# Chunked recurrence: the output scores are copied by ScalarE and masked by GpSimd, in place of a masked copy by VectorE

### Which function is being tuned?

```python
def wkv_scan(r, decay, k, v, a_vec, b_vec, s0, reverse):
    def step(s, inp):
        r_t, w_t, k_t, v_t, a_t, b_t = inp
        sa = jnp.einsum('bhvk,bhk->bhv', s, a_t)
        s = s * w_t[:, :, None, :] + sa[..., None] * b_t[:, :, None, :] + v_t[..., None] * k_t[:, :, None, :]
        return s, jnp.einsum('bhvk,bhk->bhv', s, r_t)
    ...
    s_final, ys = lax.scan(step, s0, xs, reverse=reverse)
    return jnp.swapaxes(ys, 0, 1), s_final
```

### What was edited?

`lower` of VectorE, which multiplied the output scores in PSUM by a mask and wrote them to SBUF (eight operations of 128x256 a pair), goes. ScalarE now copies them unmasked in `chunk_evict`, one operation of 128x256 for each bank right behind the two copies of that bank, and that last copy sets the bank free. GpSimd masks them in place in SBUF, one operation of 128x1024 for a direction, behind the two `chunk_strict` of the pair and ahead of the `decay` of the next round. TensorE's `outputs` waits for that.

```diff
+        def chunk_lower(pool, u, d, c, img, first):
+            if img:
+                if later(pool, f"free.A{u}.3"):
+                    pool.wait_ge(*at(f"free.A{u}.3"))
+                low = SC[u // 2 % 2][d][:, :, CH:2 * CH]
+                did(G_, pool.tensor_tensor(low, low, MD[:, d, CH:2 * CH].unsqueeze(1).to_broadcast([P, 16, CH]), ALU.mult).then_inc(pool_done, 1), f"lo{u}")
...
@@ chunk_evict
-                    if not img:
-                        marks[f"free.A{u}.{b4}"] = (A_, count[A_])
+                    if img:
+                        if u >= 4 and later(act, f"Z{u - 4}.1"):
+                            act.wait_ge(*at(f"Z{u - 4}.1"))
+                        did(A_, act.activation(odd(sc[:, 8 * g:8 * g + 8, :], q)[:, :, CH:2 * CH], t[:, :, CH:2 * CH], ACT.Copy).then_inc(scalar_done, 1))
+                    marks[f"free.A{u}.{b4}"] = (A_, count[A_])
...
@@ wkv_pool, behind chunk_strict
+                for un in pair:
+                    chunk_lower(pool, *un)
...
@@ wkv_vector
-            def lower(u, d, c, img, first, groups=(0, 1)):
...
-                    did(V, dve.tensor_tensor(odd(sc[:, 8 * g:8 * g + 8, :], q)[:, :, CH:2 * CH], t[:, :, CH:2 * CH],
-                                             MD[:, d, CH:2 * CH].unsqueeze(1).to_broadcast([P, 4, CH]), ALU.mult).then_inc(vector_done, 1), f"free.A{u}.{b4}")
...
                 if after:
                     chunk_writers(dve, *after[1])
-                    lower(*after[0], (0,))
                 update(now, 4, 1)
-                if after:
-                    lower(*after[0], (1,))
-                if after:
-                    lower(*after[1], (0,))
                 update(now, 5, 0)
                 if after:
-                    lower(*after[1], (1,))
                     chunk_begin(dve, *after[0])
...
@@ wkv_tensor, outputs
-                        if later(pe, f"free.A{u}.{2 * g + q}"):
-                            pe.wait_ge(*at(f"free.A{u}.{2 * g + q}"))
+                        if later(pe, f"lo{u}"):
+                            pe.wait_ge(*at(f"lo{u}"))
```

### Where does the old version spend its time?

The page is one execution under the profiler, slowest core; times in us unless marked ns, Lnnn a source line. Parts: engine busy times, 40 slices in busy tenths (PEclk is TensorE's granted clock), DMA queues, the critical chain, the costliest instruction groups (busy, mean ns, idle before and its releaser), DMA issues.

```text
span 3503.9 us, 63851 instructions
## 1 busy us (share of the span) xinstructions
PE 3295.4 (94%) x28640; PEld 2162.2 (62%) x28640; DVE 1428.4 (41%) x2203; ACT 1163.8 (33%) x2220; POOL 363.0 (10%) x294
## 2 busy tenths in 40 slices
PE   9999999999899988888898888899999999999998
PEld 6665444335457588886442332557788876778886
DVE  3341000024651378785410001467643445764343
ACT  3330111113451477764200001355332324533231
POOL 0010000000200275653100000010000001000000
PEclk8989999999899999999999999999999999999999
DMA  9268999985543434335399999411423212142320
GB/s 374 92 233 320 398 366 381 383 338 193 178 168 116 125 87 102 80 82 195 120 375 421 421 407 421 191 59 55 144 96 96 84 33 66 55 144 96 96 84 24
DMA packets 340209, 674.78 MB, mean 193 GB/s; under 512 B 156616, under 2 KB 248904, under 8 KB 284640
## 3 DMA queue, kind: packets, MB, share of 16 engines
q1 hardware_dynamic: 328048, 633.14, 49.7%
q0 software_dynamic: 5264, 18.68, 1.5%
q10 hardware_dynamic: 6624, 18.88, 1.4%
HBM read 636.04 MB, written 34.60 MB: 191 GB/s over the span
## 4 chain that ended last, share of the span: by engine, by line
PE 78%; DVE 8%; DMA 8%; ACT 2%; POOL 2%; issue 1%; SPq 0%; ACTq 0%; DVEq 0%; POOLq 0%
PE ps L1179 15%; PE ps L1190 5%; DMA ring<-in_moe_wu 4%; PE ps L3586 3%; PE ps L684 3%; PE ps L3585 3%; PE ps L3584 3%; PE ps L685 3%; PE ps L686 3%; PE ps L3603 3%; PE ps L3601 3%; PE ps L3602 3%; PE ps L1710 2%; PE ps L1735 2%; DMA ring<-in_moe_wg 2%; PE ps L768 2%
## 5 line engine op out<-in xcount | busy, mean ns | idle before, releaser
L1179 PE MATMUL ps<-ring,H 128*64 128x512 f32 x2016 | 480.4, 601 | 39.9 <-DMA ring<-in_moe_wu 31.0
L1311 DVE TENSOR_TENSOR scr<-ps,scr 128x512 f32<-128x512 f32 x32 | 22.1, 692 | 885.4 <-PE ps L1179 885.4
L1179 PEld LDWEIGHTS ps<-ring,H 128*64 128x64 f32 x2016 | 148.5, 137 | 326.2 <-issue 241.7
L1179 PE MATMUL ps<-ring,scr 128*64 128x512 f32 x1016 | 244.6, 600 | 30.1 <-DMA ring<-in_moe_wd 26.0
L3566 DVE TENSOR_TENSOR ring_rounded<-ring,scr_rounded 128x2048 fp32r<-128x2048 f32 x64 | 146.7, 2292 | 215.0 <-ACT scr_rounded L3559 214.6
L3586 PE MATMUL ps<-scr_rounded 128*128 128x512 f32 x512 | 203.4, 397 | 0.0
L3601 PE MATMUL ps<-scr_rounded,ring_rounded 128*128 128x512 f32 x512 | 201.6, 394 | 1.7 <-DVE ring_rounded L3566 1.7
L3603 PE MATMUL ps<-scr_rounded 128*128 128x512 f32 x512 | 202.9, 396 | 0.0
L3585 PE MATMUL ps<-H_rounded,scr_rounded 128*128 128x512 f32 x512 | 202.2, 395 | 0.0
L3559 ACT ACTIVATE scr_rounded<-ring 128x2048 fp32r<-128x2048 f32 x64 | 122.1, 1908 | 241.1 <-PE ps L3603 241.1
L3584 PE MATMUL ps<-scr_rounded,ring_rounded 128*128 128x512 f32 x512 | 200.5, 392 | 0.0
(11 more groups left out here) (548 smaller groups left out, 6676.4 us busy)
## 6 DMA issues: line engine op xcount, KB each, us to landing
ring<-in_moe_wu SPq DMA_DIRECT2D x128, 1024.0 KB, 9.4
ring<-in_moe_wd SPq DMA_DIRECT2D x127, 1024.0 KB, 9.7
ring<-in_moe_wg SPq DMA_DIRECT2D x124, 1024.0 KB, 9.6
ring<-in_mlp_w SPq DMA_DIRECT2D x64, 1024.0 KB, 5.3
ring<-in_ada_w SPq DMA_DIRECT2D x48, 1024.0 KB, 9.8
ring<-in_w_in SPq DMA_DIRECT2D x14, 1024.0 KB, 5.3
ring<-in_w_out SPq DMA_DIRECT2D x8, 1024.0 KB, 5.3
st_lw<-scr POOLq DMA_DIRECT2D x16, 384.0 KB, 3.5
```

The lines of the kernel that those rows point to most:

```text
L1179: ins = pe.matmul(bx[64 * n:64 * n + 64, :], stat_x(k), w[:, k % 4, :], start=k == 0, stop=k == KT - 1)
```

### What were the times without the change?

| what | value |
|---|---|
| median of three runs | 3510.4 us |
| the profiled execution's own time | 3505.71 us |
| its span in the profile | 3503.9 us |
| mean granted TensorE clock, share of full speed | 0.977 |
| busy in the whole span: PE, DVE, ACT, POOL | 3295.4, 1428.4, 1163.8, 363.0 us |
| busy in the 80 us from 1400 to 1480 (image steps): PE, DVE, ACT, POOL | 69.92, 61.97, 56.06, 47.57 us |
| the masked copies L2339 | 64, first at 1321.5, last at 1583.8 us; median 416 ns |
| the score copies L2144 into the same tiles | 96, median 377 to 378 ns |

### What did the forecast say?

The prediction took one dependent loop over TensorE, ScalarE and VectorE as the bound, with ScalarE late at a step's end and no engine full. It summed 16 + 4 - 6 = +14 us to 3525 us, range 3512 to 3540.

### What happened to the run time?

Slower: a run takes 0.70% more time than it did.

The kernel takes 3532.5 us (median of seven runs, 3523.8 to 3536.8), the kernel before 3506.6 us (seven runs, 3494.2 to 3518.1). The ratio is 1.0070 with a 95% interval of 1.0056 to 1.0083: slower by 20 to 29 us, 24.5 us at the middle. The profiled execution's own time is 3534.44 us, its span 3532.6 us.

A forecast was written before the change was run, and what follows sets the result against it.

The forecast's parts named there:

- 16 us for ScalarE's added copies: End of each image step: eight more ScalarE copies, 2.8 us, about 2.05 us reaching TensorE's L2510; 16 us over eight steps.
- 4 us for GpSimd's masks: Ahead of the decay: two masks need 3.8 us in a 3.67 us slot; late masks and decay cost 4 us in all.
- 6 us for a wait of TensorE that goes: TensorE's 6.2 us of waits for PSUM banks held by the removed VectorE operations come back, as ScalarE frees banks earlier.
- the half us that was charged: Each image step: late masks and a late decay together should cost about half a us.
- The strongest way to the other side: Longer ScalarE stretch hides behind TensorE's products and read of the old state; only the bank-wait gain is left, about 3504 us.

### Why the prediction had the direction right and the parts wrong

The kernel became 24.5 us slower (ratio 1.0070, interval 1.0056 to 1.0083). The prediction said 14 us slower, as 16 us for ScalarE's added copies, plus 4 us for GpSimd's masks, less 6 us for a wait of TensorE that goes. Direction and range held, the weights did not: GpSimd's term was some 18 us too low and the net of ScalarE's copies, 16 - 6, some 5 us too high. That the sum stayed in the range is partly luck, as these errors offset each other.

**The main cause is GpSimd's two output-score masks ahead of the decay.** Added alone to the kernel before, they cost 22 us (ratio 1.0062, interval 1.0041 to 1.0084). Left out of the changed kernel, they leave it at 3509.6 us, 1.0015 of the kernel before. The mechanism is the one that the prediction gave 4 us: GpSimd had 3.7 us of idle time ahead of the decay of the state, the two masks take 4.7 to 5.7 us, the decay comes late, and VectorE, which waits for it, holds up TensorE. VectorE's waits for the decay rose from 3.8 to 18.6 us. One step of the changed kernel shows the chain (start, length, idle before): the decay L2247 ends at 1433.11, VectorE's L2185 starts behind it after 3.47 us idle, and the factor L2429 of TensorE starts right behind VectorE's transposition (done at 1435.92) after 2.89 us idle.

```profile
1431.21 1.90 POOL L2247 TENSOR_TENSOR scr<-scr 128x1024 f32<-128x1024 f32 x1
...
1433.21 0.69 DVE L2185 SCALAR_TENSOR_TENSOR scr<-H,scr 128x512 f32<-128x512 f32 x1 [3.47 <-POOL scr L2247]
...
1435.21 0.71 DVE L2352 STREAM_TRANSPOSE scr<-scr 128x512 f32<-128x512 f32 x1
...
1436.03 0.69 PE L2429 MATMUL ps<-scr,ring 64*64 64x64 f32 x32 [2.89 <-issue]
```

Over the image steps TensorE's idle time ahead of the factors for which the profile names no other engine rose from 6.4 to 19.0 us. That TensorE waited for the masked scores themselves is ruled out: none of its waits in the changed kernel is for an output mask.

Three things were mis-sized in that term.

- A mask was priced at 1.91 us, the length of the decay, as the decay has the same 128x1024 elements. It takes 2.35 us undisturbed and up to 3.3 us beside a scan of VectorE that began first. The masks of 512 elements were the better measure: 1.27 us each, and twice that is 2.54. The decay's second operand is repeated along its innermost dimension and a mask's isn't; whether that is what makes the decay short wasn't tried. The Trainium skill (GPSIMD Engine Reference, 3.1, "Elementwise — side-by-side cycle accounting") gives about 2.6 cycles an element for an operation with two inputs; 1,024 elements at the 1.2 GHz that it states are an estimate of 2.2 us. The 2.35 us measured are close to it; the decay, with two inputs as well, ran below it in 1.91 us.
- The overflow was nearly 2 us a step (5.63 less 3.66), not the 0.15 us by which 3.8 us exceed 3.67, and not the half us that was charged. The steps without a fall of TensorE's clock show it: 39.8 us with the masks and 37.96 us without, so 1.85 us a step and 13 us in seven. That most of the cost begins only where the idle time ends shows with one mask in place of two: most steps stay at 37.9 to 38.0 us, and the kernel takes 3515.6 us.
- Seven steps sum to 282.8 us with the masks and to 263.0 us without, 19.8 us. At 1.85 us a step the overflow leaves some 7 us of that. About 5.4 us of them lie in two steps in which GpSimd has hardly any idle time ahead of the decay, 0.27 and 1.50 us without the masks: these take 35.48 and 36.71 us without the masks and 41.04 and 40.29 us with them. Part of the rest can be TensorE's clock. Before the change the granted clock stayed at its upper level (2.4 GHz) through all seven steps. In the changed kernel it falls to the lower one (1.2 GHz) for some 27 us in all, without the masks for some 10 us (added up from windows of 2 us). In a step of 41.5 us TensorE first waits 2.89 us at a factor, and then the clock goes down. These are the windows of that step, 8 us each (busy us and instructions of PE, PEld, DVE, ACT and POOL; PEclk, DMA share, GB/s):

```profile
1428.00:1436.00 8.00, 5.07 (x170) 4.39 (x166) 4.19 (x9) 4.46 (x10) 5.11 (x3) 1.00 0.31 68
1436.00:1444.00 8.00, 7.54 (x136) 6.97 (x138) 6.25 (x11) 5.04 (x14) 0.00 (x0) 0.57 0.63 142
1444.00:1452.00 8.00, 7.61 (x268) 7.01 (x267) 2.69 (x4) 7.66 (x23) 3.49 (x3) 1.00 0.88 192
```

The middle window is the dear one: 136 matmuls in 7.54 busy us, where the next holds 268 in 7.61. The 17 us more at half clock cost at most 8.5 us; no run isolated that share. With the masks alone added to the kernel before it is some 31 us at half clock, so at most 15 of their 22 us. Whether TensorE's waits bring the clock down was not tested.

**ScalarE's copies cost about 5 us, not 16 - 6 = 10.** With the masks left out and the copies kept, the kernel took 2 to 8 us more than before. The prediction read TensorE's level-5 matmul as waiting for ScalarE's last factor copy, which ended 0.09 us ahead of it. But that matmul takes the first direction first, and the first direction's copy had ended at 1510.18, 0.9 us before the matmul began at 1511.08: the second direction's two copies were not needed yet. So there was some slack. ScalarE's stretch from the level-4 factor to the last one grew by 1.7 us (11.33 to 13.05), but the step, with the masks left out, only by 1.0 (36.97 to 37.96).

**The 6 us that were to come back did not.** TensorE's 6.2 us of waits for banks held by VectorE's masked copy are gone, but ahead of another product it waits 5.4 us for ScalarE's score copies, 4.3 us of that for the last copy of a bank; without the masks it is 5.4 us for the last copies. The wait changed its owner.

**The strongest way to the other side**, that the longer ScalarE stretch hides behind TensorE's products and the kernel takes 3504 us, did not come about: with ScalarE's half alone the kernel took 3509.6 us, hidden in part but without the gain.

**A first theory behind the result fell too.** It said that the masks cost only by making the decay late, and that behind the decay they would be free. With the masks moved there the kernel took 3543.6 us, 11 us more than with them ahead; and added there to the kernel before, with ScalarE untouched, they cost 38 us. VectorE's two operations behind the decay read both operands from SBUF, and while a mask ran they took 2.77 and 2.83 us instead of 0.69 and 0.68. In the changed kernel a VectorE operation with one operand in PSUM took 0.67 us while the masks ran. The masks' GpSimd time is therefore dear at both places, by two mechanisms: a late decay with the masks ahead of it, and blocked VectorE operations with them behind it. The Trainium skill says so of this pair ("SBUF — State Buffer", "Who interferes with whom"): a VectorE instruction with two SBUF inputs contends with a GpSimd instruction that reads SBUF, and one of the two waits out the other whole. The trace agrees, with 2.77 us of VectorE beside masks that average 2.56 us. With the masks behind the decay TensorE's clock weighs more, too: in both of these kernels it stood at its lower level for some 48 us of the seven steps, against 27 us with the masks ahead in the changed kernel. That costs at most 24 us, so how the 38 us divide between the blocked operations and the clock stays open.

### What carries over to other kernels?

Price an operation on an off-path engine against the idle time ahead of the next operation that another engine waits for, step by step: in these runs what fitted was nearly free, and the rest was paid in full each step. Take the price from an operation of the same kind, the mask of half the size here, not from one that only has as many elements. Before you move work to GpSimd off the path, look at what VectorE does at that moment: here its operations with two operands in SBUF stood still behind the moved work.

### What did the runs show of the hardware?

- A VectorE operation held up by GpSimd shows as a long operation, not as idle time: 0.69 us became 2.77 us, with only 0.36 us of idle time before it. In the window from 1330 to 1600 the two lines behind the decay were busy for 41.5 us in 24 operations with the masks behind the decay, against 17.6 us in 26 in the kernel after. Beside the masks of the kernel after, operations with one operand in PSUM took 0.67 and 0.69 us.
- It goes both ways: in the two steps below, whichever began first held up the other. With one mask ahead of the decay, the mask took 2.35 us where it began 0.39 us before VectorE's scan (L2173, two operands in SBUF), and the scan took 3.05 us. In another step the scan began 0.17 us before the mask and took 1.31 us, and the mask took 3.33 us (from 1538.91). With two masks ahead, a scan beside them made 4.7 us into 5.63:

```profile
1498.67 2.35 POOL L2116 TENSOR_TENSOR ring<-ring,scr 128x1024 f32<-128x1024 f32 x1
1499.06 3.05 DVE L2173 TENSOR_TENSOR_SCAN scr<-scr,H 128x512 f32<-128x512 f32 x1
...
1538.74 1.31 DVE L2173 TENSOR_TENSOR_SCAN scr<-scr,H 128x512 f32<-128x512 f32 x1
```

- The granted clock of TensorE fell to 1.2 GHz for about 7 us behind a wait of 2.9 us, in steps that had run at 2.4 GHz throughout before the change. There 16 score matmuls (L2236) took 2.08 us, where they take 1.16 at the upper level.
